# A hybrid decoder step: sample states of the scan copied out by ScalarE and added by GpSimd, and compact states for the linear attention

## What was changed

In the first block the linear attention's states become compact, 128 x 64 for a state (all four heads under one another) and 128 x 512 for the eight sample states. The products that make and use them become one small matmul for each head at its own rows and columns of PE, and the masks go. The sums for the new sample states move from the middle to behind the last group ahead of the attention. The first of the normalizations moves ahead of the attention, the second from step 1 to step 2, and the next split of weights moves behind the softmax of step 0.

```diff
-            G, eG, kE, S0, St, Ws = carve(U_t, [(1, T), (1, T), (1, T), (NB, GDV), (2, GDV), (GH, TS)])
+            G, eG, kE, S0, St, Ws = carve(U_t, [(1, T), (1, T), (1, T), (NB, GV), (2, GV), (GH, TS)])
...
-            GLA_NORM_AT = {1: ((0, 0), (0, 1)), 4: ((1, 0),), 6: ((1, 1),)}
+            GLA_NORM_AT = {2: ((0, 1),), 4: ((1, 0),), 6: ((1, 1),)}
...
-                        e.matmul(PS[:, 6 + c % 2, 0:GDV], kEt[:, c, :], gv[:, c, :], start=True, stop=True)\
...
+                            e.wait_ge(sem("gla_state"), c - 1)
+                        for h in range(GH):
+                            ins = e.matmul(PS[h * GK:(h + 1) * GK, 6 + c % 2, 0:GV], kEt[:, c, h * GK:(h + 1) * GK],
+                                           gv[:, c, h * GV:(h + 1) * GV], start=True, stop=True, tile_position=(0, h * GK))
+                        ins.then_inc(sem("gla_local"), 1)
...
-                                e.matmul(PS[:, 6, p2 * TS + b * NI:p2 * TS + (b + 1) * NI], S0[:, b, p2 * P:(p2 + 1) * P],
-                                         qE[:, SEQ + b * NI:SEQ + (b + 1) * NI], start=(p2 == 0 and b == 0), stop=False,
...
+                        for b in range(NB):
+                            for h in range(GH):
+                                p2, h2 = divmod(h, 2)
+                                r = slice(h * GK, (h + 1) * GK)
+                                e.matmul(PS[h2 * GV:(h2 + 1) * GV, 6 + p2, b * NI:(b + 1) * NI], S0[r, b, :],
+                                         qE[r, SEQ + b * NI:SEQ + (b + 1) * NI], start=(b == 0), stop=False,
...
-                                ins = e.matmul(PS[:, 4 + b // 2, (b % 2) * GDV:(b % 2 + 1) * GDV], kEm[r, b, :],
-                                               gv[r, NCH, :], start=True, stop=True)
...
+                        for b in range(NB):
+                            r = slice(b // 4 * 32, (b // 4 + 1) * 32)
+                            for h in range(GH):
+                                ins = e.matmul(PS[h * GK:(h + 1) * GK, 6 + b // 4, b % 4 * GV:(b % 4 + 1) * GV], kEm[r, b, h * GK:(h + 1) * GK],
+                                               gv[r, NCH, h * GV:(h + 1) * GV], start=True, stop=True,
+                                               tile_position=(r.start, h * GK))
...
-                        if n == ATT_FROM - 1:
-                            group(n, 0, 2)
-                            gla_sample_state()
-                            group(n, 1, 2)
-                        elif n >= 3:
+                        if n >= 3:
                             group(n)
...
                             gla_norm_sums()
+                        if n == ATT_FROM - 1:
+                            gla_sample_state()
...
                         e.wait_ge(sem("gla_local"), c + 1)
                         if c >= 1:
-                            e.wait_ge(sem("gla_state"), 2 * c)
-                        e.tensor_tensor(masked, PS[:, 6 + c % 2, 0:GDV], hmask[:], ALU.mult).then_inc(sem("gla_masked"), 1)
-                        if c >= 1:
                             e.wait_ge(sem("gla_o"), c)
-                        e.tensor_scalar(St[:, (c + 1) % 2, :], St[:, c % 2, :], eG[:, (c + 1) * P - 1:(c + 1) * P], None,
-                                        ALU.mult).then_inc(sem("gla_state"), 1)
-                        e.wait_ge(sem("gla_masked"), c + 1)
-                        e.wait_ge(sem("gla_state"), 2 * c + 1)
-                        e.tensor_tensor(St[:, (c + 1) % 2, :], St[:, (c + 1) % 2, :], masked, ALU.add)\
-                            .then_inc(sem("gla_state"), 1)
-
-                    def after_group(n):
+                            e.wait_ge(sem("gla_state"), c)
+                        e.scalar_tensor_tensor(out=St[:, (c + 1) % 2, :], in0=St[:, c % 2, :],
+                                               scalar=eG[:, (c + 1) * P - 1:(c + 1) * P], in1=PS[:, 6 + c % 2, 0:GV],
+                                               op0=ALU.mult, op1=ALU.add).then_inc(sem("gla_state"), 1)
...
                     for n in range(ATT_FROM):
-                        if n == ATT_FROM - 1:
-                            e.wait_ge(sem("gla_new"), 1)
-                            e.wait_ge(sem("gla_new_local"), NB)
-                            flat = S0.rearrange("p b v -> p (b v)")
-                            e.tensor_tensor(flat, PS[:, 4:8, :].rearrange("p b n -> p (b n)"), flat, ALU.add)\
-                                .then_inc(sem("gla_new"), 1)
-                        after_group(n)
...
                                 .then_inc(sem("gla_new"), 1)
+                        if n == ATT_FROM - 1:
+                            gla_norm(0, 0)
+                            e.wait_ge(sem("gla_new"), 1)
+                            e.wait_ge(sem("gla_new_local"), 1)
+                            flat = S0.rearrange("p b v -> p (b v)")
+                            half = flat.rearrange("p (r n) -> p r n", r=2)
+                            e.tensor_tensor(half, PS[:, 6:8, 0:4 * GV], half, ALU.add).then_inc(sem("gla_new"), 1)
+                        else:
+                            split_ahead(n)
                     for s in range(NS):
                         if 1 <= s <= NU:
                             normalize(s - 1)
@@ -2526,8 +2532,11 @@
...
                                 .then_inc(sem("cin_kept"), 1)
+                        if s == 0:
+                            split_ahead(ATT_FROM - 1)
                         if part:
-                            after_group(n)
+                            keep_group(n)
```

```diff
+            new_parts = [x.rearrange("p h t -> p (h t)")[:, 0:NB // 2 * P] for x in (E_[:, 1], EC[:, 1])] \
+                + [Gm[:, 1, 0:NB // 2 * P]]
...
                     for b in range(NB):
-                        e.wait_ge(sem("ssd_new"), b + 1)
+                        e.wait_ge(sem("ssd_new"), b // (NB // 2) + 1)
...
+                    for b in range(NB):
+                        e.wait_ge(sem("h0_turned"), b + 1)
+                        if b == 0:
+                            e.wait_ge(sem("ssd_exps"), 7)
+                        e.tensor_tensor(h0n[:, b], h0n[:, b], bc(decN.rearrange("p (j b) -> p b j", b=NB)[:, b, :], 2, P),
+                                        ALU.mult).then_inc(sem("h0_decayed"), 1)
+                    for half in range(2):
+                        bs = slice(half * NB // 2, (half + 1) * NB // 2)
+                        e.wait_ge(sem("h0_decayed"), NB)
+                        for j in range(NJ):
+                            e.wait_ge(sem("new_kept"), NJ * half + j + 1)
+                            ins = e.tensor_tensor(h0n[:, bs, j, :], h0n[:, bs, j, :],
+                                                  new_parts[j].rearrange("p (b n) -> p b n", n=P), ALU.add)
+                        ins.then_inc(sem("ssd_new"), 1)
...
                             e.wait_ge(sem("dec_pt_kept"), NJ)
                             e.wait_ge(sem("h0T_kept"), NB)
                         else:
-                            e.wait_ge(sem("ssd_new"), NB // 2)
+                            e.wait_ge(sem("new_kept"), NJ)
...
+                    new_states(0)
                     values(VALUES_AT[8])
                     segments(9)
-                    new_states(0)
                     turn_o()
+                    new_states(1)
                     outputs(4)
                     local(4)
                     e.wait_ge(sem("ssd_exps"), NK)
                     e.wait_ge(sem("y_summed"), 3)
                     y_sums(0)
-                    new_states(1)
                     e.wait_ge(sem("ssd_state"), 2 * NCH)
...
+                    def keep_new(half):
+
+                        e.wait_ge(sem("ssd_new_local"), half + 1)
+                        if half:
+                            e.wait_ge(sem("ssd_new"), 1)
+                        for j in range(NJ):
+                            e.activation(new_parts[j], PS[:, NEW_BANKS[j], :], ACT.Copy).then_inc(sem("new_kept"), 1)
...
                     squares(2)
-                    exps(8)
                     e.wait_ge(sem("v_used"), 1)
                     out_hi(e, u_out)
+                    exps(8)
                     for b in range(2, NB):
                         keep_h0(b)
+                    keep_new(0)
                     exps(9)
...
                     for kt in READY[2:]:
                         e.activation(mix_tile(0, kt), mix[:, kt, :], ACT.Copy).then_inc(sem("mix_hi"), 1)
+                    keep_new(1)
                     squares(NP_ - 1)
...
-                    def new_state(b):
-
-                        half, q = divmod(b, NB // 2)
-                        e.wait_ge(sem("ssd_new_local"), half + 1)
-                        for j in range(NJ):
-                            ins = e.scalar_tensor_tensor(out=h0n[:, b, j, :], in0=h0n[:, b, j, :],
-                                                         scalar=decN[:, j * NB + b:j * NB + b + 1],
```

(77 more changed lines are left out.)

3 lines of the change are left out of this document (removed).

## The program it belongs to

```python
def token_mixers(h, st_ssd, st_conv, st_gla, k_buf, v_buf, n_abs, keep, lp):
    proj = h @ lp['w_in']
    z, xbc, dt_raw, gq, gk, gv, gr, g_lr, aq, ak, av = split_cols(proj, IN_SPLITS)
    ...
    y, ssd_new = ssd_chunked(xs, dt, A, bs, cs, st_ssd)      # 6 heads of 64 x 128 states
    ...
    o, gla_new = gla_chunked(q, k, v, glog, st_gla)          # 4 heads of 32 x 64 states
    ...
    att = dilated_attention(aq, k_ctx, v_ctx, k_buf.shape[1], n_abs)
    mix = jnp.concatenate([y, o, att], axis=-1) @ lp['w_out']
```

## Baseline

| what | before |
|---|---|
| median of 3 runs | 2556.95 us (2548.42 to 2567.2) |
| profiled execution | 2554.86 us, span 2553.2 us |
| mean granted clock of TensorE, of full speed | 0.982 |
| PE busy | 2462.1 us (96%) |
| DVE busy | 1659.9 us (65%) |
| ACT busy | 1046.7 us (41%) |
| POOL busy | 15.3 us (1%), 45 instructions |

### Its profile

The page is one execution under the profiler, slowest core; times in us unless marked ns, Lnnn a source line. Parts: engine busy times, 40 slices in busy tenths (PEclk is TensorE's granted clock), DMA queues, the critical chain, the costliest instruction groups (busy, mean ns, idle before and its releaser), DMA issues. The chain is left out here.

```text
span 2553.2 us, 48939 instructions
## 1 busy us (share of the span) xinstructions
PE 2462.1 (96%) x19053; PEld 2304.6 (90%) x19053; DVE 1659.9 (65%) x2856; ACT 1046.7 (41%) x1701; POOL 15.3 (1%) x45
## 2 busy tenths in 40 slices
PE   7999999899998999999999999998999989999998
PEld 5998998898876999899999999988989679999997
DVE  8862783564866787278478438636558667855854
ACT  5541452332454354145255325424136435532532
POOL 0000000000000000000000000000000000000000
PEclk9999999999998999999999999999999989999999
DMA  8246336521132323633232553463121323223331
GB/s 303 67 146 221 94 94 203 162 75 58 63 110 92 83 65 110 222 107 90 83 83 83 163 179 95 134 212 113 59 70 51 115 86 83 83 85 89 95 89 60
DMA packets 398242, 285.67 MB, mean 112 GB/s; under 512 B 18273, under 2 KB 396439, under 8 KB 397702
## 3 DMA queue, kind: packets, MB, share of 16 engines
q1 hardware_dynamic: 397676, 283.36, 36.5%
q10 hardware_dynamic: 410, 0.18, 0.0%
HBM read 271.71 MB, written 11.79 MB: 111 GB/s over the span
## 5 line engine op out<-in xcount | busy, mean ns | idle before, releaser
L347 PE MATMUL PS<-f_xH,f_wqH 128*128 128x288 f32 x2224 | 659.2, 296 | 3.1 <-issue 3.0
L347 PE MATMUL PS<-f_xL,f_wqH 128*128 128x288 f32 x2224 | 656.1, 295 | 0.0
L347 PE MATMUL PS<-f_xH,f_wqL 128*128 128x288 f32 x2224 | 654.0, 294 | 0.0
L347 PEld LDWEIGHTS PS<-f_xH,f_wqH 128*128 128x128 f32 x2224 | 416.8, 187 | 5.9 <-issue 5.4
L347 PEld LDWEIGHTS PS<-f_xH,f_wqL 128*128 128x128 f32 x2224 | 418.8, 188 | 0.0
L347 PEld LDWEIGHTS PS<-f_xL,f_wqH 128*128 128x128 f32 x2224 | 417.5, 188 | 0.0
L347 PE MATMUL PS<-f_actH,f_wqH 128*128 128x288 f32 x1408 | 323.7, 301 | 1.3 <-DVE f_wqL L987 1.3
L347 PE MATMUL PS<-f_actL,f_wqH 128*128 128x288 f32 x1408 | 315.3, 295 | 0.0
L347 PE MATMUL PS<-f_actH,f_wqL 128*128 128x288 f32 x1408 | 315.2, 295 | 0.0
L746 DVE SCALAR_TENSOR_TENSOR xT<-PS,modT,xT 128x288 f32<-128x288 f32 (+1 forms) x80 | 41.4, 517 | 367.2 <-PE PS L347 367.2
L347 PEld LDWEIGHTS PS<-f_actH,f_wqH 128*128 128x128 f32 x1408 | 230.1, 189 | 27.0 <-issue 25.0
(11 more groups left out here) (511 smaller groups left out, 4479.2 us busy)
## 6 DMA issues: line engine op xcount, KB each, us to landing
wslot<-in_ffn_w_in SPq DMA_DIRECT2D x176, 512.0 KB, 4.9
masks<-in_w_mod SPq DMA_DIRECT2D x42, 1536.0 KB, 6.5
wslot<-in_ffn_w_out SPq DMA_DIRECT2D x64, 384.0 KB, 4.0
wslot<-in_w_in SPq DMA_DIRECT2D x44, 512.0 KB, 4.5
wslot<-in_ffn_w_out SPq DMA_DIRECT2D x64, 320.0 KB, 3.3
setup<-in_w_mod SPq DMA_DIRECT2D x6, 1536.0 KB, 12.9
wslot<-in_w_out SPq DMA_DIRECT2D x16, 512.0 KB, 4.6
dec<-in_cache_attn_k SPq DMA_DIRECT2D x16, 384.0 KB, 4.4
```

Source lines behind the costliest of these rows:

```text
L347: ins = e.matmul(outs[j], w, x_hl[j][part], start=(start and w is wh and part == 0), stop=(stop and w is wl), skip_group_check=True)
```

## Timing with the edit

New time over old: 0.987, so faster.

The changed kernel takes 2523.52 us (median of 4 runs, 2522.18 to 2524.55), the kernel before on the same chip 2555.6 us. The ratio is 0.987, with a 95% interval of 0.9832 to 0.9907: 32 us faster, where 7 us were forecast. Run again on another chip beside a later experiment, the changed kernel took 2524.84 us against 2558.88 us (ratio 0.9855, 0.9813 to 0.9897).

A forecast was written before the change was run, and what follows sets the result against it. PE was taken to bound the kernel, busy for 96% of the span. 2 x (-4.7 + 1.0), or 7 us less with little for the matmuls, from a median of 2557 gave 2549 us, range 2537 to 2562.

The forecast's parts named there:

- PE bounds the kernel, and only its short waits can move: Whole kernel: PE is busy for 96% of the span, so the change can only move PE's short waits, once per layer.
- The linear attention's matmuls: Linear attention: its matmuls become more in number but narrower, counted at 0 to 1 us.
- The copy's wait of 1.28 us: Attention's start: PE waits for a copy behind a 2.29 us DVE addition; expected to go nearly whole.
- The wait of 3.45 us for the transposed probabilities: Attention's start: PE waits behind four operations of a normalization, reciprocals of 1.94 us among them; expected to go nearly whole.
- The scan block ends 1 us later in each layer: Scan block's end: 3.18 us leave DVE, but a longer chain of copies, GpSimd additions and DMA issues ends about 1 us later.
- 2 x (-4.7 + 1.0): Two layers: both attention waits go, 4.7 us per layer, and the scan block ends 1.0 us later; 7 us less.

## Afterwards

### Why the time fell by 32 us and not by 7

The main cause is PE's own time in the linear attention. In the kernel before, the states of four heads lay as diagonal blocks with zeros beside them, and full-size products worked on the zeros too; the change makes one narrow product for each head. From the turned keys to the attention's first scores PE was busy for 39.13 us in the first layer and 37.49 in the second, and in the changed kernel for 29.40 and 29.30. With the compact states alone in the kernel before, the time fell from 2553.75 to 2539.73 us on one chip, and this stretch by 10.3 and 8.7 us.

For the whole change the stretch is 11.5 and 10.0 us shorter. Of these, 1.8 us per layer are idle time. The granted clock there was 0.92 and 0.96 and is 1.00, which as an estimate is 3.4 and 1.7 us. What is left, 6.3 and 6.5 us, is the products themselves.

- **PE bounds the kernel, and only its short waits can move.** The first half is right: PE is busy for 97% of the span after the change. The second half is wrong. Of the 32.9 us between the two spans, 22.6 us are busy time of PE and 10.3 us are idle time. Busy time was taken as fixed, though the change replaces matmuls, and though the clock can stretch them.
- **The linear attention's matmuls: 0 to 1 us per layer.** This is the step that failed; by the sum above they gave 6.3 and 6.5 us. Three places make nearly all of it. The 32 instructions of 128 x 128 by 8 columns for the sample outputs took 3.65 us, 114 ns each, with PE's weight loads busy nearly all the time; the 64 instructions of 32 x 64 by 8 columns take 1.11 us, 17 ns each. From one of the four chunks to the next it was 4.68 us and is 4.06 us. The sums for the new states went from 2.00 to 0.99 us. The Trainium skill ("TensorE: Matmul & The Clock Gate", "LDWEIGHTS (loading the stationary operand)") gives the load's time as its columns over 1.2 GHz; for 128 columns that is an estimate of 107 ns. The trace agrees, with 114 ns. The narrow products have half the columns and take less than a sixth of the time; they also lie at different rows and columns of PE, and no run separates the two.
- **The clock was left out.** In the kernel before, the granted clock fell to 0.50 right behind the wide products of 8 columns, with PE busy all the time, and stayed there for nearly 7 us in the first layer; in the changed kernel it is 1.00 through that stretch. With 16 such wide products, whose results nobody reads, added to the changed kernel, the stretch became 6.5 us longer in each layer, the clock fell to 0.50 behind them, and the kernel took 2537.62 us instead of 2523.52. Of the 6.5 us in the first layer, 4.0 are the products themselves, and the remaining 2.5 us are what follows them at half clock. That is not the whole of the gain: at an equal mean clock of 0.984 on one chip, an execution of the kernel before took 2552.64 us and one of the changed kernel 2527.12 us.
- **The copy's wait of 1.28 us goes.** Right: the first scores follow the sums of the new states with no wait.
- **The wait of 3.45 us for the transposed probabilities goes nearly whole.** Half right: it went to 1.67 us. Its worth was larger than the wait that was taken from it. With the normalizations and the split behind the last group put back, the wait was 3.45 us again, the stretch from the first scores to the first values was 19.5 and 18.6 us instead of 14.5 and 16.0, and the kernel took 2532.97 us instead of 2524.84 on the same chip. Of these 7.6 us, 4.6 are idle time and 3.0 are busy time, most of it by a lower clock behind the wait.
- **The splits of weights ahead of the attention were put at nothing.** A miss: only the last split was named as moved, but all of them moved from behind the copy of their group to the end of DVE's and ACT's work for it. Before, a split of 2.29 us on DVE stood ahead of the decayed operands of the next level, and PE waited 4.9 us, in four waits, for the level scores. With the splits put back these waits returned and the kernel took 2532.71 us, on another chip, instead of 2523.52. The waits are 4.9 us of that difference of 9.2 us; the rest moved with the low clock, whose place in this stretch differs between executions of the same kernel (99.4 us and 102.8 us), and it stays open how much of it belongs to the order.
- **The scan block ends 1 us later in each layer.** The direction and the chain are right: ACT's copies behind its conversions, then three additions on GpSimd, then SP. The size was too small: PE's wait for the next block went from 5.71 to 7.37 us, 1.7 us per layer. With the scan block of before put back, the kernel took 2518.54 us instead of 2523.52, on another chip, and the wait was 5.71 us again; whether the cost is more than the wait is not clear of noise. One addition of 512 elements takes GpSimd 1.26 us. The Trainium skill ("GPSIMD Engine Reference", "3.1 Elementwise — side-by-side cycle accounting") has 4497 ns for an addition of 2048 elements, which as an estimate is 1.1 us for 512; the trace agrees roughly.

The forecast added up two waits and the scan block, 2 x (-4.7 + 1.0), and had next to nothing for the products and no term for the clock or the splits. PE's idle time fell by 10.3 us, not far from the 7 us of the sum, but not for its reasons alone: 4.9 us of it are the waits at the splits, and the wait for the transposed probabilities went only by half. What was measured, in runs with one part each, is about -14 us for the compact states, -8 us for the order at the attention's start, -9 us for the order of the splits and +5 us for the scan block. These add to -26 us, of -32 and -34 us for the whole change in its two series. The missing 6 to 8 us stay open. The clock, which moves by some us from one execution to the next, and the different chips do not let the parts add up more closely, and the first part was measured in the kernel before and the others in the changed one.

### What to carry to other kernels

Where PE is busy for nearly the whole span, ask of each small product what it costs PE: here a product with 8 moving columns was paid by its weight load, 114 ns for 128 x 128, so the zeros in the stationary tile were paid in full, and the price stands in the rows as busy time over count. Look at the granted clock behind a run of such products before calling busy time fixed. An operation that only prepares later work, such as a split of weights, belongs behind the operands that PE waits for next: here that order was worth 4.9 us of waits.

### What the runs showed of the hardware

- The granted clock fell from 1.00 to 0.50 with PE busy for the whole of the time before: 3.65 us of 32 instructions of 128 x 128 by 8 columns in the kernel before, and 3.97 us of them where they were added, were each followed by 0.50 (where they were added, it fell in their last 0.8 us). The 64 instructions of 32 x 64 by 8 columns, 1.11 us, were not. Over all profiled executions the stretch from the turned keys to the attention's first scores was below full clock in all four layers with the wide products (0.90 to 0.96) and at 1.00 in all twelve without them.
- The place of the low clock is not fixed by the program. The changed kernel's stretch from the mixer's start to the turned keys took 99.4 us in both layers of one execution, and 102.8 and 100.2 us in another. On one chip the kernel before took 2551.42 us with a mean clock of 0.982 and 2571.48 us with 0.975. The Trainium skill ("TensorE: Matmul & The Clock Gate", "What's actually happening") says that the number of slow matmuls at the start of one and the same kernel differs from run to run. Here the trace shows the like far behind the start.
- While GpSimd multiplied tiles in SBUF, DVE operations with both inputs in SBUF took longer: 1.19 us instead of 0.55 us for 384 elements, and 2.92 us instead of 2.29 us for a split of 2048 elements. The Trainium skill ("SBUF — State Buffer", "Who interferes with whom") says that a DVE instruction with two SBUF inputs contends with a GpSimd instruction that reads SBUF. The trace agrees.
